# Down projection of five of eight FFN groups from seven half-size products, with groups of 12 and 8 in another order

**Profile.** How to read it: one execution, slowest core, us unless ns; L and a number is a source line. 1 busy time by engine, 2 the same in 40 slices (tenths; PEclk the granted TensorE clock), 3 DMA queues, 4 the chain that set the end, 5 groups by cost and what they waited for, 6 DMA issues and landing times.

```text
span 2685.3 us, 37253 instructions; the slowest of 8 cores (2671.7 to 2685.3 us)
## 1 busy us (share of the span) xinstructions
PE 2625.6 (98%) x12926; PEld 1250.1 (47%) x12926; DVE 1383.3 (52%) x2190; ACT 560.9 (21%) x1062; POOL 149.4 (6%) x274
## 2 busy tenths in 40 slices
PE   6999999999999999999999999999999999999997
PEld 2565545534444444444444444444444444444443
DVE  4644333576465455445544653359455435525546
ACT  4301334321011111111153013442101001101112
POOL 2000000000000000000000000000000000000001
PEclk9999999999999999999999999999999999999999
DMA  9899977744544654554489336215364354445434
GB/s 235 136 147 167 197 179 169 183 98 78 102 88 74 142 93 88 114 110 84 82 185 242 72 75 154 101 46 96 63 110 81 73 93 84 83 75 94 87 70 142
DMA packets 67508, 308.32 MB, mean 115 GB/s; under 512 B 7552, under 2 KB 9728, under 8 KB 45312
## 3 DMA queue, kind: packets, MB, share of 16 engines
q0 software_dynamic: 40976, 243.84, 49.1%
q1 hardware_dynamic: 26352, 62.09, 7.2%
HBM read 494.68 MB, written 26.74 MB: 194 GB/s over the span
## 4 chain that ended last, share of the span: by engine, by line
PE 94%; DMA 3%; DVE 1%; issue 1%; POOL 0%; ACT 0%; DVEq 0%; ACTq 0%; POOLq 0%; SPq 0%
PE ps L840 38%; PE ps L886 22%; PE ps L650 16%; PE ps L781 4%; PE ps L671 4%; PE ps L804 4%; PE ps L860 2%; PE ps L601 1%; DMA wsl<-w_v 1%; PE ps L629 1%; PE ps L617 1%; DMA wsl<-w_u 1%; DVE xT L1179 1%; DMA wsl<-w_o 0%; PE ps L641 0%
## 5 line engine op out<-in xcount | busy, mean ns | idle before, releaser
L886 PE MATMUL ps<-ym,wsl 128*128 128x512 bf16 x2816 | 609.6, 379 | 0.0
L886 PEld LDWEIGHTS ps<-ym,wsl 128*128 128x128 bf16 x2816 | 275.6, 98 | 332.6 <-issue 1.1
L1526 DVE TENSOR_TENSOR xT<-ps,xT 128x512 f32<-128x512 f32 x256 | 177.0, 691 | 350.3 <-PE ps L886 350.1
L840 PE MATMUL ps<-hT,wsl 128*128 128x512 bf16 x1344 | 317.5, 379 | 0.6 <-DVE ym L1473 0.6
L840 PE MATMUL ps<-hx,wsl 128*128 128x512 bf16 x1344 | 303.8, 379 | 0.0
L840 PE MATMUL ps<-hT,wx 128*128 128x512 bf16 x1344 | 303.8, 379 | 0.0
L650 PE MATMUL ps<-hT,wsl 128*128 128x512 bf16 x1024 | 224.4, 380 | 0.0
L650 PE MATMUL ps<-ym,wsl 128*128 128x512 bf16 x1024 | 222.0, 379 | 0.0
L1099 ACT ACTIVATE ym<-ps 128x512 f32<-128x512 f32 x84 | 50.1, 597 | 750.3 <-PE ps L840 727.3
L840 PEld LDWEIGHTS ps<-hT,wsl 128*128 128x128 bf16 x1344 | 131.4, 98 | 159.4 <-issue 1.3
L840 PEld LDWEIGHTS ps<-hx,wsl 128*128 128x128 bf16 x1344 | 131.5, 98 | 158.6
(11 more groups left out here) (160 smaller groups left out, 2199.4 us busy)
## 6 DMA issues: line engine op xcount, KB each, us to landing
wsl<-w_gate POOLq DMA_DIRECT2D x44, 1024.0 KB, 8.0
wsl<-w_up POOLq DMA_DIRECT2D x44, 1024.0 KB, 7.9
wsl<-w_down POOLq DMA_DIRECT2D x48, 768.0 KB, 6.4
xst<-x SPq DMA_DIRECT2D x128, 256.0 KB, 5.6
wsl<-w_out POOLq DMA_DIRECT2D x16, 1024.0 KB, 10.2
y<-xT SPq DMA_DIRECT2D x32, 512.0 KB, 9.7
xT<-x POOLq DMA_DIRECT2D x16, 512.0 KB, 34.5
wsl<-w_v POOLq DMA_DIRECT2D x8, 1024.0 KB, 14.6
```

The lines of the kernel that those rows point to most:

```text
L840: mm = pe.matmul(ps[:, banks.bank["made", p, name, q, r], :], lhsT=w[:, k, :], rhs=MOVING[m][:, k, :], start=(opens and k == 0), stop=(k = ...
L886: m = pe.matmul(ps[:, b, :], lhsT=w[:, k * PW + cc * 128:k * PW + (cc + 1) * 128], rhs=hid[t][:, k, :], start=(k == 0), stop=(k == nf - 1))
L1526: dve.tensor_tensor(out=xR[:, t, oc, :], in0=psum("dn", p, gi, t, oc), in1=xR[:, t, oc, :], op=ALU.add).then_inc(*dve_out.tick("dn", p, gi ...
```

**Starting point.**

| what | us |
|---|---|
| time, median of 3 executions (2682.41 to 2958.06) | 2685.38 |
| profiled execution, its own time | 2686.86 |
| its span, slowest core (cores 2671.7 to 2685.3) | 2685.3 |
| TensorE matmul busy | 2625.6 (98%) |
| VectorE busy | 1383.3 (52%) |
| ScalarE busy | 560.9 (21%) |
| down projection matmuls (L886), 2,816 | 609.6 |
| granted TensorE clock, mean of the cores | 0.994 to 0.997 |

**Computes.**

```python
def swiglu(h, w_gate, w_up, w_down):
    return (jax.nn.silu(h @ w_gate) * (h @ w_up)) @ w_down
...
        # channel mixer
        h = rmsnorm(x, norm_ffn_g[l])
        x = x + swiglu(h, w_gate[l], w_up[l], w_down[l])
    return rmsnorm(x, final_norm_g)
```

**Modification.** The groups become 12, 12, 8, 12 in the first pass and 12, 12, 12, 8 in the second. In groups 0 and 1 of the first pass and 0, 1 and 2 of the second, the down projection is computed as 2x2 blocks too: the two tiles, the two 128-column halves of a panel, and the even and odd chunks of the group. A down panel is then seven products of six matmuls (336 matmuls in a group) in place of 48 matmuls. VectorE makes five sums of hidden chunks per pair of chunks (`sum_hid`), five sums of weight blocks per panel (`weights`), and eight adds per panel (`down_out`) where it made four; ScalarE copies one product per panel. The sums of hidden chunks lie in a new buffer `hs` and in `xst` and `rmix`, which are idle then; the squares of the second pass's input move to the last group of the first pass and its statistics to the start of the second. `wx` goes from six to five blocks, and the scratch for DMA descriptors from 8192 to 4096 bytes. The diff, cut to its core:

```diff
-FF_GROUPS = [(0, 8), (8, 12), (20, 12), (32, 12)]
-LAST = len(FF_GROUPS) - 1
+FF_GROUPS = [[(0, 12), (12, 12), (24, 8), (32, 12)], [(0, 12), (12, 12), (24, 12), (36, 8)]]
+LAST = 3
+HALVED = [(0, 1), (0, 1, 2)]
...
-SUMS_AFTER = (1, 2)
-
 PRODUCTS = (2, 5, 4, 1, 3, 7, 6)
+FIRST_DOWN = (5, 2, 1, 4, 3, 7, 6)
 BANK_OF = {2: 0, 4: 0, 7: 0, 5: 1, 3: 1, 6: 1, 1: 2}
...
-def products_of(gi):
-
-    f0, nf = FF_GROUPS[gi]
+def products_of(p, gi):
+
+    f0, nf = FF_GROUPS[p][gi]
     first = 1 if gi == 0 else 0
     return [(name, f0 // 2 + i) for i in range(first, nf // 2) for name in ("gate", "up")]
 
 
-PRODUCT_PANELS = [panel for gi in range(LAST + 1) for panel in products_of(gi)]
-PER_PASS = len(PRODUCT_PANELS)
+def downs_of(p, gi):
+    return [("down", p, gi, i) for i in range(8)] if gi in HALVED[p] else []
+
+
+PRODUCT_PANELS = [[what for gi in range(LAST + 1) for what in products_of(p, gi) + downs_of(p, gi)]
+                  for p in range(NPASS)]
...
+def sum_blocks(n):
+
+    turn = (1, 4, 2)
+    return {7: 3 * (n % 2), 1: turn[n % 3], 6: turn[(n - 1) % 3]}
...
-    nc = bass.Bass("TRN2", target_bir_lowering=False, dynamic_dma_scratch_size=8192)
+    nc = bass.Bass("TRN2", target_bir_lowering=False, dynamic_dma_scratch_size=4096)
...
-        wx = sb("wx", [128, 2, 3, HALF, 128], BF16)
+        wx = sb("wx", [128, 5, HALF, 128], BF16)
+        hs = sb("hs", [128, NHID // 2, T], BF16)
...
+        early_sums = xring[:, :, :].rearrange("p c n -> p (c n)").bitcast(BF16).rearrange("p (c n) -> p c n", c=8)
+        mix_sums = [r[:, :].bitcast(BF16).rearrange("p (c n) -> p c n", c=2) for r in rmix]
+        H_SUM = {1: [hs[:, k, :] for k in range(6)], 2: [early_sums[:, k, :] for k in range(6)],
+                 5: [early_sums[:, 6, :], early_sums[:, 7, :], mix_sums[0][:, 0, :], mix_sums[0][:, 1, :],
+                     mix_sums[1][:, 0, :], mix_sums[1][:, 1, :]]}
...
+        def moving(what, m, k):
+
+            if what[0] != "down":
+                return MOVING[m][:, k, :]
+            if m in H_SUM:
+                return H_SUM[m][k]
+            t, h = {3: (0, 0), 7: (0, 1), 6: (1, 0), 4: (1, 1)}[m]
+            return hid[t][:, 2 * k + h, :]
...
+        def blocks(j, what):
+
+            nk = halves(what)
+            w = wsl[SLOT[j]][:, 0:2 * nk * PW]
+            if what[0] == "down":
+                w = w.rearrange("p (k h n) -> p k h n", h=2, n=PW)
+                return w[:, :, 0, 0:128], w[:, :, 0, 128:256], w[:, :, 1, 0:128], w[:, :, 1, 128:256]
...
-            for n in range(32, 96):
+            sp.wait_ge(*summed.at("panel", SLOT_OF["down", 0, HALVED[0][-1], 7][0]))
+            for n in range(32, 64):
...
-                    if p == 0:
-                        stat("mix", 0, t)
-                        stat_tok("mix", 0, t)
+                    stat("mix", p, t)
+                    stat_tok("mix", p, t)
...
                     if m not in (2, 5):
                         pe.wait_ge(*prepared.at(p, n, m))
                     if m == 4:
-                        pe.wait_ge(*act_out.at("second", p, name, q))
+                        pe.wait_ge(*act_out.at("second", p, *what))
                     if m == 3:
-                        pe.wait_ge(*dve_out.at("second_fifth", p, name, q))
+                        pe.wait_ge(*dve_out.at("second_fifth", p, *what))
                     if m in (7, 6):
-                        pe.wait_ge(*(act_out if name == "gate" else dve_out).at("crossed", p, name, q, m == 6))
-                    w = stationary(m, j, p * PER_PASS + n)
-                    for k in range(HALF):
-                        mm = pe.matmul(ps[:, banks.bank["made", p, name, q, r], :], lhsT=w[:, k, :],
-                                       rhs=MOVING[m][:, k, :], start=(opens and k == 0),
-                                       stop=(k == HALF - 1 and m in (7, 6, 1)), skip_group_check=True)
-                    mm.then_inc(*summed.tick("product", p, name, q, m))
...
+                        pe.wait_ge(*(act_out if what[0] == "gate" else dve_out).at("crossed", p, *what, m == 6))
+                    w = stationary(p, n, m, j)
+                    for k in range(nk):
+                        if what[0] == "down" and what[3] == 0:
+                            q = FF_GROUPS[p][what[2]][0] // 2 + k
+                            if m in (3, 4):
+                                pe.wait_ge(*hid_done(p, m - 3, 2 * q + m - 3))
+                            else:
+                                pe.wait_ge(*hid_sums.at(p, q, m))
+                        mm = pe.matmul(ps[:, banks.bank[("made", p) + what + (r,)], :], lhsT=w[:, k, :],
+                                       rhs=moving(what, m, k), start=(opens and k == 0),
+                                       stop=(k == nk - 1 and m in (7, 6, 1)), skip_group_check=True)
+                    mm.then_inc(*summed.tick("product", p, *what, m))
...
-                    for name, q in products_of(gi):
-                        n = PRODUCT_PANELS.index((name, q))
-                        _, j = panel(p, name, q)
+                    for what in products_of(p, gi) + downs_of(p, gi):
+                        n = PRODUCT_PANELS[p].index(what)
+                        _, j = panel(p, *what)
                         landed(j)
-                        for m in PRODUCTS:
-                            product(name, q, n, m)
+                        for m in (FIRST_DOWN if what[0] == "down" and what[3] == 0 else PRODUCTS):
+                            product(what, n, m)
                         close(j)
+                    if gi in HALVED[p]:
+                        continue
...
-                    for name, q in products_of(gi):
-                        n = PRODUCT_PANELS.index((name, q))
-                        act.wait_ge(*summed.at("product", p, name, q, 2))
+                    for what in products_of(p, gi) + downs_of(p, gi):
+                        n = PRODUCT_PANELS[p].index(what)
+                        act.wait_ge(*summed.at("product", p, *what, 2))
                         if n >= 2:
-                            act.wait_ge(*dve_out.at("made", p, *PRODUCT_PANELS[n - 2], 1))
-                        act.activation(out=chain[n % 2], in_=psum("made", p, name, q, 0), func=AF.Copy
-                                       ).then_inc(*act_out.tick("second", p, name, q))
-                        if name == "up":
+                            act.wait_ge(*dve_out.at("made", p, *PRODUCT_PANELS[p][n - 2], 1))
+                        act.activation(out=chain[n % 2], in_=psum("made", p, *what, 0), func=AF.Copy
+                                       ).then_inc(*act_out.tick("second", p, *what))
+                        if what[0] != "gate":
...
-                    if p == 0 and gi in SUMS_AFTER:
-                        for r in range(2):
-                            act.wait_ge(*dve_out.at("made", p, *products_of(gi)[-1], r))
-                        first = 32 + 16 * SUMS_AFTER.index(gi)
-                        for n in range(first, first + 16):
-                            _, _, tt, c = STAGED[n]
-                            act.wait_ge(*xst_land[n % 4].at(n))
-                            square(xst[n % 4], T, "mix", 1, tt, c)
-                        act.wait_ge(*sq_added.at("mix", 1, tt, c))
...
                             if p == 0:
-                                n = 64 + nn
+                                n = 32 + nn
                                 _, _, tt, c = STAGED[n]
                                 act.wait_ge(*xst_land[n % 4].at(n))
+                                square(xst[n % 4], T, "mix", 1, tt, c)
                                 to_h("mix", G_MIX, 1, tt, c, xst[n % 4])
...
                 def weights(n, m):
 
-                    name, q = PRODUCT_PANELS[n]
-                    js = SLOT_OF[name, q]
-                    b11, b12, b21, b22 = blocks(js[p])
-                    extra = wx[:, (p * PER_PASS + n) % 2, :, :, :]
+                    what = PRODUCT_PANELS[p][n]
+                    j = SLOT_OF[what][p if what[0] != "down" else 0]
+                    b11, b12, b21, b22 = blocks(j, what)
                     if m == 7:
-                        dve.wait_ge(*w_land[SLOT[js[p]]].at(js[p]))
+                        dve.wait_ge(*w_land[SLOT[j]].at(j))
                         if n >= 2:
-                            before = PRODUCT_PANELS[n - 2]
-                            dve.wait_ge(*summed.at("panel", SLOT_OF[before][p]))
-                        ins = dve.tensor_tensor(out=extra[:, 2], in0=b21, in1=b22, op=ALU.add)
+                            dve.wait_ge(*summed.at("product", p, *PRODUCT_PANELS[p][n - 2], 6))
+                        ins = dve.tensor_tensor(out=block_sum(p, n, 7), in0=b21, in1=b22, op=ALU.add)
                     elif m == 4:
                         ins = dve.tensor_tensor(out=b21, in0=b21, in1=b11, op=ALU.subtract)
                     elif m == 1:
```

(143 more changed lines are left out.)

30 lines of the change are left out of this document (18 added, 12 removed).

**Estimate beforehand.** The prediction took TensorE as the bound, with matmuls 94% of the chain that ended last. Its terms were 2685.4 - 52.0 (fewer matmuls) + 6 (waiting) = 2639 us, range 2631 to 2657.

**After the run.** Change in run time: -1.6%.

The changed kernel takes 0.9842 of the time of the kernel before, 95% interval 0.9819 to 0.9864. That is 2642.16 us against 2682.41 to 2685.56 us before, so the change is worth some 42 us, within 2%. The median of the first four executions is 2780.84 us, since three of them had one die's TensorE at a lower granted clock, and these three are left out of the comparison. Two further executions took 2641.44 and 2642.19 us. The profile is of the execution of 2642.16 us: span 2640.6 us, cores 2633.1 to 2640.6 us, granted clock 0.994 to 0.995.

The account below looks back on a forecast made before the run.

Parts of the forecast that it names:

- 240 matmuls less: In the five groups of 12 whose down projection is halved, 240 fewer matmuls save 52.0 us, all on the path.
- One matmul costs 0.2165 us and the products run at the same pace: On TensorE, a down matmul costs 0.2165 us, and the gate and up products run at 0.217 us each.
- VectorE needs 8.1 us of each panel's 9.1 us and does not set the pace: In a halved down panel, VectorE's eight adds and five weight sums fit TensorE's 9.1 us with 1.0 us to spare.
- The case that the prediction feared: VectorE's late sums make each of 40 down panels take 12.1 us, adding 69 us: 2754 us; slower by over 2%, chance 0.03.
- Some 1 to 2 us of waiting at the head of each halved group, 6 us in all: Where each of five halved groups starts, the last hidden sums come late and TensorE waits, an estimated 6 us in all.
- The new group sizes and the moved squares do not change TensorE's work: New group sizes and second-pass norm squares moved into the first pass's last group leave TensorE's work unchanged; no time was forecast.
- Nothing else changes: Over the whole kernel, the sum holds only the 52.0 us saved and the 6 us of waiting.

**Why the prediction was close, and which step failed.**

The prediction was 2639 us in a range of 2631 to 2657; the changed kernel took 2642.16 us. It forecast 52.0 us from 240 matmuls less, 6 us of waits at the heads of the halved groups, and nothing else on the path.

The main cause of the outcome is the 240 matmuls. In the FFN TensorE starts one every 0.2158 us, before and after, so 240 fewer save 51.8 us. With the products taken out again and everything else of the change kept, the gain is gone: the time is 0.9988 of the kernel before (0.9942 to 1.0033), and the two FFN stages are 19.2 and 27.2 us longer than with them. Those 46.4 us are the 51.8 us less the waits at the heads of the groups.

*One matmul costs 0.2165 us and the products run at the same pace.* This was right: 0.2158 us in plain and product stretches alike. The four rows of the gate and up products in the page before add up to 1083.8 us of busy time for 4,704 matmuls, which is 0.230 us each, because overlapping matmuls of different groups are counted in both; the prediction took the pace from the chain's share instead, and that was sound.

*VectorE needs 8.1 us of each panel's 9.1 us and does not set the pace.* This was right: the panel takes 9.07 us, VectorE is busy 7.9 us of it and waits 1.15 us for TensorE. The adds took 0.69 us as before. The weight sums took 0.55 us and not the 0.51 us that scaling by width gave, as part of a sum's time doesn't shrink with it: 0.42 us at 512 columns, 0.55 at 768, 0.68 at 1024. The Trainium skill's page "VectorE: DVE Perf Modes", section "The TRN2 errata — SBUF-src ops pay a fixed extra latency per instruction", gives (N + 151) cycles at 0.96 GHz for a float32 sum of N elements, and its section "The perf-mode tier table (the rule you actually need)" gives a bf16 sum in SBUF twice the rate. By both, an estimate for 768 columns is (384 + 151) / 0.96 = 557 ns, and the trace agrees within 2% with 549 to 551 ns. The eight adds and five sums add up to 8.3 us but fit in 7.9 us because a queued step starts before the one ahead has quite ended (0.60 us from start to start for an add of 0.69 us). The case that the prediction feared, VectorE's queue stretching each panel to 12.1 us, did not come near.

*Some 1 to 2 us of waiting at the head of each halved group, 6 us in all.* This was right in place and size: 0.9 to 1.5 us a group, 5.8 us in all.

*The new group sizes and the moved squares do not change TensorE's work.* This step failed, as far as it stood for "they cost nothing". TensorE's work is the same, but the end of the kernel is not set by TensorE's work. The last group of the second pass is now one of 8. TensorE ends an output every 1.73 us there in place of every 2.59 us, and VectorE, with an add, a sum of squares and two products of the kernel's output y for each of the last outputs, needs 2.52 us. It falls 5.0 us behind, the last statistic (the sum of squares for the last norm, added up by TensorE) waits for it, TensorE is idle for 6.0 us, its granted clock falls meanwhile to 0.50, the 1.2 GHz level, and the statistic takes 1.8 us longer. From the last down matmul to the end the kernel takes 26.4 us in place of 19.8 us. With no halved group left and the same order of groups it took 26.7 us; with a group of 12 last again, and four halved groups in place of five, it took 20.6 us. With one product of y per output in place of two, VectorE's last add came 1.6 us behind the last down matmul and not 5.0 us, which shows its queue as the cause of the delay. So a term of 6.6 us was missing, larger than the waits that were forecast. The moved squares themselves cost next to nothing: TensorE's sums for the second pass's input norm changed places, -3.4 us in the FFN of the first pass and +3.8 us at the start of the second.

*Nothing else changes.* A second, smaller term was missing with the other sign. Because the buffer of the input's loads now holds sums, the change holds these loads back, and they no longer run beside the last weights of the attention. The stretch from the start to the FFN of the first pass is 2.6 us shorter. With one wait added to the kernel before, which holds back the same loads, that stretch fell from 561.0 to 558.0 us, and TensorE's wait for those weights from 2.6 to 0.2 us.

The terms together: -51.8 + 5.8 + 6.6 - 2.6 = -42.0 us, and +0.4 us for the new place of those sums and some 0.5 us of short waits of the gate and up products and beside the last group, against -41.1 us measured between the mean spans. The prediction's sum gave -46 us. The two terms that it had right carry the result; that the time came out 3 us from the forecast is in part luck, as one missing term takes back part of the other.

**What to carry to other kernels.**

Where a change makes the last stage shorter for the engine that sets the pace, work out the step of the engine behind it as well: here a group of 12 gave VectorE 2.59 us per output for work of 2.52 us, and a group of 8 gave it 1.73 us. The fifth halved group saved 10.4 us of matmuls, and the kernel got 2.6 us of it; the rest went to that last group and to one more group head. Also look at what a change holds back or starts later: its buffers set when transfers start, and a transfer that nobody needs yet can cost TensorE a wait for one that it does (2.6 us here, on the mean of the cores, and 0.2 us with those transfers held back).

**What the runs showed of the hardware.**

When VectorE made products from SBUF alone while GpSimd began its own share of y, GpSimd stood still. The kernel that makes one final product of y per output in place of two leaves VectorE eleven such products in a row behind its last add. Five GpSimd multiplies of 128x512 ran from 2621.42 us on; the row of that line on core 5 (min, median and max in ns):

```profile
L593 POOL TENSOR_TENSOR xT<-xT,hx x5: 1265/1271/4082, 2621.4 to 2629.1; 128x512 f32<-128x512 f32 x5
```

The longest took 4.08 us against 1.27 us: it began while VectorE's products from `xT` and `hx` ran, and ended 1.2 us after their last at 2624.3 us. The other cores show the same: this multiply began 7.2 to 8.8 us behind the last down matmul, and on all eight it ended 11.3 us behind it. In the changed kernel VectorE reads the norm from PSUM in that stretch, and the five take 6.17 us in a row, without a stop. The Trainium skill's page "SBUF — State Buffer", section "Who interferes with whom", says that a VectorE instruction with two SBUF inputs contends with a GpSimd instruction that reads SBUF, and that one with at most one, outside the two-port modes, does not. The trace agrees on both. It also shows that the stop lasted to the end of the run of VectorE products and not of one only: four were still to come when the multiply on core 5 began.
